# Second attention of a two-block transformer kernel: absorbed query matrix, norm factors behind the products, output layer in two halves

### What does this kernel compute?

```python
def latent_attention(q_lat, kv_lat, k_rope_raw, q_norm, w_q_up, kv_norm, w_kv_up):
    q = (rmsnorm(q_lat, q_norm) @ w_q_up).reshape(B, S, 8, 64 + 32)      # q_nope, q_rope
    q_rope = apply_rope(q[..., 64:], cos, sin)
    kv = (rmsnorm(kv_lat, kv_norm) @ w_kv_up).reshape(B, S, 8, 64 + 64)  # k_nope, v
    k_rope = apply_rope(k_rope_raw)                                      # one for all heads
    s = (q_nope . k_nope + q_rope . k_rope) * 96 ** -0.5
    return softmax(s) @ v

# in second_block
h = modulate(rmsnorm(x), sh_a, sc_a)                 # shifts and gates from c @ w_ada
qa, ka, va, q_lat, kv_lat, k_rope_raw = split(h @ w_in)
o_a = windowed_gqa(qa, ka, va, swa_sink)             # 8 query heads, 2 key heads, window 128
o_b = latent_attention(...)
mixed = concatenate([rmsnorm(o_a, out_norm_swa), rmsnorm(o_b, out_norm_mla)], -1)
x = x + g_a * (mixed @ w_out)
h = modulate(rmsnorm(x), sh_f, sc_f)
x = x + g_f * peer(h, ...)   # query layer, key scores, top 16 of 128 x 128, rows of two expert tables
return rmsnorm(x, final_norm)
```

### What was edited?

- **Query tiles.** Only four of the eight query tiles go through the ring. The other four are fetched from POOL's queue into the modulation slots as soon as all 48 modulation tiles are used, ahead of the late tiles. The rotations of the keys move behind the first four query tiles.
- **One matrix.** For each head the query up matrix (nope part) and the key up matrix are multiplied into one of 256 x 128 (`up_keys`), 16 products, before the key/value projections; ScalarE copies it out between its inputs. It takes the place of four of five warming products. The latent query, times its gain but without its norm factor, is multiplied with it, and the factor is applied to the result together with the scale. The rope queries are made and turned for all heads in two chunks of 128. The two latent chunks are folded twice, into two banks, so that ScalarE squares one while VectorE multiplies the other with the gain.
- **Order of scores.** Latent scores come right behind those of the window heads, the value products behind them, and then the transposes. Adding the band and taking the maximum is one instruction.
- **Output layer.** Four tiles for the windowed half, written as soon as units 0 and 1 are attended, and four for the latent half, each half with its own banks. The norm factors are per token, so they are applied to the wide sums: ScalarE scales the first half, VectorE scales the second and adds. The sum of squares for each token comes from a product with one column of ones.
- **Behind it.** The scale of the modulation is multiplied in before the norm factor is there. Key scores are read from PSUM. Three small operations in `find_experts` are merged or dropped.

The weight array `small` is 2560 columns instead of 3072.

```diff
-N_QK1, N_V1, N_OUT, N_KV2, N_Q2, N_QUERY, N_SUB = 13, 5, DC, 4, DC, 2 * DC, 2
+N_QK1, N_V1, N_OUT, N_KV2, N_Q2, N_QUERY, N_SUB = 13, 5, DC, 4, DC // 2, 2 * DC, 2
...
+            pool.wait_ge(s["ada_used"], N_ADA)
+            for i in range(DC - N_Q2):
+                pool.dma_start(q_tiles[:, i, :], weights_q[N_Q2 + i]).then_inc(s["q_tiles_landed"], 16)
             pool.wait_ge(s["tile_used"], T_KV2)
...
@@ ScalarE, behind every second input chunk of the opening
+                    act.wait_ge(s["up_keys_made"], q + 1)
+                    nc.scalar.activation(up_keys[:, up_keys_head(q):up_keys_head(q) + 3:2, :, :].rearrange("p h c n -> p h (c n)"),
+                                         up_keys_bank[q][:, :].rearrange("p (h n) -> p h n", h=2), ACT.Copy).then_inc(s["up_keys_set"], 1)
...
@@ TensorE, ahead of the opening
-            stay_warm(bank[5], 5)
+            def make_up_keys(q):
+                for i, c in itertools.product(range(2), range(QR_C)):
...
+                    ins = nc.tensor.matmul(up_keys_bank[q][:, (i * QR_C + c) * P:(i * QR_C + c + 1) * P],
+                                           weights_of("q_nope_t")[rows, (h // 2 * QR_C + c) * P:(h // 2 * QR_C + c + 1) * P],
+                                           weights_of("k_up_t")[rows, h // 2 * P:(h // 2 + 1) * P], start=True, stop=True)
+                ins.then_inc(s["up_keys_made"], 1)
+            pe.wait_ge(s["second_landed"], 2 * 16)
+            make_up_keys(0)
+            pe.wait_ge(s["rstd_set"], 4)
+            make_up_keys(1)
+            stay_warm(bank[3], 1)
+            pe.wait_ge(s["power_set"], 2)
+            make_up_keys(2)
+            make_up_keys(3)
...
@@ TensorE, behind the opening
+            pe.wait_ge(s["own_h_set"], 1)
+            pe.wait_ge(s["up_keys_set"], 4)
+            for c in range(N_Q2):
+                own_layer(T_Q2 + c, c, own_h, q_banks, WIDE_Q)
+            sum_squares(bank[6][:, 0:N2], [squares[:, 0, 0:N2]])
...
+            pe.wait_ge(s["q_tiles_landed"], 16 * (DC - N_Q2))
+            for c in range(N_Q2, DC):
+                own_product(q_tiles[:, c - N_Q2, :], c, own_h, q_banks, WIDE_Q).then_inc(s["q_tiles_used"], 1)
             stay_warm(bank[3], 1)
             pe.wait_ge(s["wide_q_set"], 2)
-            fold(bank[5], wide_q, range(Q_CHUNKS)).then_inc(s["q_folded"], 1)
-            stay_warm(bank[3], 1)
+            fold(bank[2], wide_q, (4, 5))
+            fold(bank[3], wide_q, (4, 5))
+            fold(bank[5], wide_q, range(4)).then_inc(s["q_folded"], 1)
...
+            for h in range(HEADS):
+                for c in range(QR_C):
+                    ins = nc.tensor.matmul(bank[0][:, h * OWN:(h + 1) * OWN], up_keys[:, h, c, :], v2_q[:, c, :], start=(c == 0), stop=(c == QR_C - 1))
+            ins.then_inc(s["q_abs_made"], 1)
             own_scores(0)
             own_scores(1)
...
+            own_scores(2)
+            own_scores(3)
...
             own_turn_probs(0)
             own_turn_probs(1)
             own_attend(0)
             own_attend(1)
+            own_turn_probs(2)
+            own_turn_probs(3)
+            pe.wait_ge(s["values_set"], 1)
+            pe.wait_ge(s["own_normed_set"], 1)
+            for c in range(4):
+                own_layer(T_OUT2 + c, c, mixed2, [bank[2], bank[3]], D, alone=True)
+            sum_half(0)
+            own_attend(2)
+            own_attend(3)
+            pe.wait_ge(s["own_normed_set"], 2)
+            for c in range(4, DC):
+                own_layer(T_OUT2 + c, c, mixed2, [bank[5], bank[6]], D, alone=True)
+                if c == 5:
+                    pe.wait_ge(s["rstd_set"], 8)
+                    sum_half(1)
+            stay_warm(bank[1], 1)
+            for side in range(2):
+                pe.wait_ge(s["wide_out_set"], side + 1)
+                ins = fold(bank[4], wide_out, range(4 * side, 4 * side + 4))
...
@@ VectorE
+            nc.vector.tensor_tensor(v2_q[:, :, :], bank[3][:, 4 * OWN:6 * OWN].rearrange("p (c n) -> p c n", n=OWN),
+                                    over_tokens(vcols("q_norm"), QR_C), ALU.mult).then_inc(s["latent_set"], 1)
...
+            nc.vector.scalar_tensor_tensor(out=q_abs[:, :, :], in0=bank[0][:, 0:N2].rearrange("p (h n) -> p h n", n=OWN), scalar=float(QK) ** -0.5,
+                                           in1=over_chunks(own_rstd, HEADS), op0=ALU.mult, op1=ALU.mult).then_inc(s["q_abs_set"], 1)
...
+                    step(nc.vector.tensor_tensor_reduce(score2[u][:, 0:N2], own_score_bank[u][:, 0:N2], cst2("band"), 1.0, LOWEST, ALU.add, ALU.max, highest))
+            def take_attended(half):
...
+                nc.vector.tensor_tensor(mixed2[:, chunks, :], attended_bank[half][:, 0:P].rearrange("p (c n) -> p c n", n=OWN),
+                                        over_tokens(vcols("out_norm")[:, chunks], 4), ALU.mult).then_inc(s["own_normed_set"], 1)
...
+            for side in range(2):
+                nc.vector.scalar_tensor_tensor(out=wide_out[:, at], in0=bank[5 + side][:, :], scalar=rstds[1][:, 1:2], in1=swa_out[:, at],
+                                               op0=ALU.mult, op1=ALU.add).then_inc(s["wide_out_set"], 1)
```

More of the change, by code:

```diff
@@ L1165, in own_layer @@
                     tile = late[:, t - T_LATE, :]
-                rows = slice(c % GROUPS * OWN, (c % GROUPS + 1) * OWN)
-                for b, at in zip(banks, range(0, n, 512)):
-                    ins = nc.tensor.matmul(b[rows, 0:min(512, n - at)], src[:, c, :], tile[:, at:min(at + 512, n)], start=(c < GROUPS), stop=(c >= DC - GROUPS))
-                ins.then_inc(s["tile_used"], 1)
+                own_product(tile, c, src, banks, n, alone).then_inc(s["tile_used"], 1)
             def fold(dst, wide, chunks):
@@ L1210, in own_scores @@
                 else:
-                    rows = slice(NOPE, QK)
                     for j in range(4):
@@ L1662, in turn @@
                 return nc.vector.tensor_tensor(dst, tmp0, tmp1, ALU.add)
-            rr = slice(NOPE, QK)
+            for u in range(2):
+                step(nc.vector.tensor_copy(score2[u][:, N2:N2 + 1], vcols("sinks2")[:, u:u + 1]))
+            dve.wait_ge(s["rot_done"], 1)
+            turn(kv2[:, KV_ROPE, :], kv2[:, KV_ROPE, :], bank[0][:, 0:N2], cst2("cos32"), cst2("sin32"),
+                 rope_tmp[:, 0, :], rope_tmp[:, 1, :]).then_inc(s["k_rope_set"], 1)
             dve.wait_ge(s["rstd_set"], 6)
```

297 lines of the change are left out of this document (151 added, 146 removed).

### Where does the old version spend its time?

How to read it: one execution, slowest core, us unless ns; L and a number is a source line. 1 busy time by engine, 2 the same in 40 slices (tenths; PEclk the granted TensorE clock), 3 DMA queues, 4 the chain that set the end, 5 groups by cost and what they waited for, 6 DMA issues and landing times.

```text
span 559.0 us, 8345 instructions; the slowest of 8 cores (545.1 to 559.0 us)
## 1 busy us (share of the span) xinstructions
PE 470.3 (84%) x3318; PEld 371.2 (66%) x3318; DVE 354.1 (63%) x729; ACT 212.1 (38%) x394; POOL 114.3 (20%) x149
## 2 busy tenths in 40 slices
PE   7999998999999899999989999989988400935555
PEld 3799985689699899999979999675444200201112
DVE  2665588667885787878677767871423868323452
ACT  5543349765364345454535444431312201000010
POOL 2113000010001111111111110400000687777400
PEclk8899999999999899999989999999669755886678
DMA  8889570049449899999989897799032699999980
GB/s 235 258 206 321 178 222 15 2 125 318 148 117 307 273 275 307 310 300 303 299 268 292 295 295 254 235 336 352 9 109 119 203 279 308 311 315 313 334 330 19
DMA packets 36584, 132.66 MB, mean 237 GB/s; under 512 B 4401, under 2 KB 4801, under 8 KB 36290
## 3 DMA queue, kind: packets, MB, share of 16 engines
q0 software_dynamic: 18688, 69.73, 38.6%
q1 hardware_dynamic: 17712, 62.35, 35.5%
q10 hardware_dynamic: 146, 0.06, 0.1%
HBM read 131.97 MB, written 0.15 MB: 236 GB/s over the span
## 4 chain that ended last, share of the span: by engine, by line
PE 59%; DMA 12%; POOL 11%; DVE 10%; issue 5%; ACT 3%; SPq 0%; ACTq 0%; DVEq 0%; POOLq 0%
PE psum L982 10%; PE psum L984 10%; PE psum L983 9%; POOL u_rows L572 6%; DMA ada_slots<-w_ada 5%; DMA u_rows<-up_experts,expert 4%; POOL v_rows L572 4%; PE psum L1138 4%; PE psum L1140 4%; PE psum L1139 4%; PE psum L1085 2%; PE psum L1168 2%; PE psum L1331 2%; PE psum L1071 2%; DMA vec<-vectors 2%
## 5 line engine op out<-in xcount | busy, mean ns | idle before, releaser
L982 PE MATMUL psum<-x_high,w_high 128*128 128x256 f32 (+1 forms) x536 | 153.9, 287 | 5.4 <-DVE x_low L1404 2.9
L984 PE MATMUL psum<-x_high,ring_low 128*128 128x256 f32 (+1 forms) x536 | 153.1, 286 | 0.0
L983 PE MATMUL psum<-x_low,w_high 128*128 128x256 f32 (+1 forms) x536 | 153.1, 286 | 0.0
L1364 DVE TENSOR_TENSOR ring_low<-ring,w_high 128x1024 fp32r<-128x1024 f32 x96 | 117.0, 1220 | 35.1 <-ACT w_high L644 35.0
L644 ACT ACTIVATE w_high<-ring 128x1024 fp32r<-128x1024 f32 x96 | 101.1, 1056 | 65.5 <-PE psum L984 36.4
L982 PEld LDWEIGHTS psum<-x_high,w_high 128*128 128x128 f32 x536 | 103.0, 192 | 8.6 <-issue 5.3
L984 PEld LDWEIGHTS psum<-x_high,ring_low 128*128 128x128 f32 x536 | 103.2, 193 | 0.0
L983 PEld LDWEIGHTS psum<-x_low,w_high 128*128 128x128 f32 x536 | 102.6, 191 | 0.1
L1331 PE MATMUL psum<-v_rows,weighted 128*32 128x512 f32 x128 | 48.1, 823 | 59.7 <-DMA v_rows<-down_experts,expert 33.7
L1395 DVE CUSTOM_DVE_ANT_0 ada_slots<-ada_slots,cond 128x1024 f32<-128x1024 f32 x48 | 58.7, 1222 | 26.7 <-DMA ada_slots<-w_ada 26.5
L1331 PEld LDWEIGHTS psum<-v_rows,weighted 128*32 128x32 f32 x128 | 11.1, 137 | 96.3 <-issue 52.9
(11 more groups left out here) (279 smaller groups left out, 606.9 us busy)
## 6 DMA issues: line engine op xcount, KB each, us to landing
ring<-weights SPq DMA_DIRECT2D x110, 512.0 KB, 6.9
ada_slots<-w_ada POOLq DMA_DIRECT2D x48, 512.0 KB, 6.9
late<-weights POOLq DMA_DIRECT2D x12, 512.0 KB, 12.4
ring<-weights_q SPq DMA_DIRECT2D x8, 384.0 KB, 5.6
small_sb<-small POOLq DMA_DIRECT2D x1, 1536.0 KB, 14.2
real_rows<-bias_line POOLq DMA_DIRECT2D x1, 1468.5 KB, 10.5
resid<-x_t SPq DMA_DIRECT2D x2, 544.0 KB, 9.4
consts<-const POOLq DMA_DIRECT2D x1, 856.5 KB, 7.3
```

The lines of the kernel that those rows point to most:

```text
L982: nc.tensor.matmul(b[:, 0:n], cut_cols(high, c), xh, start=(c == 0), stop=False)
L983: nc.tensor.matmul(b[:, 0:n], cut_cols(high, c), xl, start=False, stop=False)
L984: ins = nc.tensor.matmul(b[:, 0:n], cut_cols(low, c), xh, start=False, stop=(c == DC - 1))
L1364: nc.vector.tensor_tensor(ring_low[:, u % RING, :], ring[:, u % RING, :], w_high[:, u % HIGHS, :].bitcast(F32), ALU.subtract).then_inc(s[" ...
```

### How fast was the old version?

| | us |
|---|---|
| median of three runs | 563.15 |
| lowest, highest | 560.52, 587.92 |
| profiled execution, its device time | 560.82 |
| its span on core 2, first to last instruction | 559.0 |
| spans of the eight cores | 545.1 to 559.0 |
| TensorE busy | 470.3 (84%) |
| VectorE, ScalarE, POOL busy | 354.1, 212.1, 114.3 |

### What happened to the run time?

New time over old: 0.985, so faster.

The changed kernel took 554.07 us (median of four runs, 551.59 to 592.52) beside 562.06 us of the kernel before on the same chip; the ratio is 0.985, 95% interval 0.980 to 0.990. The longest executions, 587.92 and 592.52 us, are of a slower state in which the cores of one die show a lower granted clock; such executions are left out of every ratio, and no ratio is given where only one or two are left. The profiled execution of the changed kernel took 554.98 us, the span on its slowest core, core 7, was 553.2 us.

The account below looks back on a forecast made before the run. Bound by DMA-limited row fetches, left unchanged, and the 62.4 us serial chain before the expert list. Terms sum to 12.75, less 1.0 for stalls: 11.8 off 560.82 gives 549.0, 550 adding half of 2.3; range 544 to 556.

Parts of the forecast that it names:

- Part 1: Key/value end to fold: four query tiles fetched early, so no DMA wait; fold begins 6.3 us earlier.
- Fold: Fold of the latent chunks: done twice, 16 instructions instead of 12, costing 0.45 us.
- Products ahead of the scores: Between fold and first scores: new products take 5.7 us against 5.95, gaining 0.2 us.
- Part 3: First scores to the output fold's end: 8.2 us saved at full clock, 5.5 us after an allowance for the clock.
- The 2.7 us set aside for the clock: Scores to output: of 6.7 us extra at half clock, 2.7 lost, the clock returning in scores and value products.
- Part 4: Output to first expert list: work moved under a wait, a copy dropped, small operations merged; 1.2 us gained, bounds 0.7 and 1.4.
- Stalls: Whole chain: 1.0 us taken off the gain, as the strict order makes softmax hops wait behind value products.
- Fetch stretch and tail: From first expert list to end: fetches and the 18 us after them untouched, so an earlier list carries through whole.
- C: Rival: clock falls in the small products or between softmax steps, staying down until the output tiles; 553 to 554, chance 0.19.
- E: Rival: fewer warming products before the key/value projections, so 1.2 GHz until the list; slower, 567 us, chance 0.04.
- D: Rival: early query tiles arrive no earlier, sharing DMA queues with late tiles; 555 to 556 us, chance 0.08.
- B: Rival: the clock stays at 2.4 GHz, gaining 15.4 us; 545 to 546 us, chance 0.20.

Follow-up runs that it names:

- e15_values_behind_fold: Changed kernel with the value products moved from behind the latent scores to behind the fold, after one added warming product; one run 546.24 us.
- e1_unsplit: Changed kernel with the sum of the second half's squares moved behind the last output tile; ratio 0.986 to the kernel before.
- e13_warm_twice: Changed kernel with value products ahead of the fold replacing a warming product, and warming products added before the rotary query products and among the absorbed-query products; 549.92 and 547.23 us.
- e5_halves_together: Changed kernel with the second half's attention products moved ahead of the first output half; ratio 0.989 to the kernel before.
- e12_q_tiles_by_sync: Changed kernel with the four late query tiles issued from SP's queue ahead of the first output tile instead of from POOL; ratio 1.003 to the kernel before.

### Why was the prediction right and wrong?

The time is inside the range of 544 to 556 and the sign is right, but 554.07 lies outside the forecast's own spread of 548 to 553, and the gain of 11.8 us was 4 too many. Of the signs that the prediction named, the fold came (5.3 us behind the key/value end, for 5) and the fetch stretch (106.3 us; its tail took 20.2 for 18); the first scores came at 16.0 in place of 12.5 us and the list at 54.3, outside the 46 to 51. By its own steps, as differences of the medians in the table:

- **Part 1, 6.3 us**: 5.4. The fold begins at 5.29 where 5.14 was worked out. The mechanism and the cover are right (no wait on DMA on any core). The size was core 2's, whose tiles had come later (11.32) than the median core's (10.69).
- **Fold, -0.45**: -0.47.
- **Products ahead of the scores, +0.2**: -2.9, from 5.92 (18.04 less the fold's end, 12.12) to 8.8 (15.97 less 7.19). This is the first step that failed: the 32 absorbed-query instructions, put at 3.74 us, took 6.8 in the median (5.6 to 6.9). The price of 0.117 us for an instruction of 128x128 weights was right (3.66 us for 32 in e15_values_behind_fold), but it is one at full clock, and the clock falls ahead of or among them, for lack of the wide products that stood behind the fold and had been dropped (a warming product) or moved behind the scores (the value products). I had looked for the fall only behind them.
- **Part 3, +5.5**: +3.4, from 25.8 to 22.4. One term was mis-sized: "four output tiles 1.9" for the second half was 3.8, as the sum in their middle undoes the four side by side (e1_unsplit). And the start was core 2's 26.8, where the median core had 25.8. The 2.7 us set aside for the clock were near the mark, but by another way. On the four cores of e13_warm_twice that kept 2.4 GHz this piece took 18.2 us, with the split and without the value products; with the 1.7 us of these that is 19.9, an estimate, and the changed kernel took 2.5 more. (Less the 1.9 of the split it is 18.0, for the 18.6 worked out at full clock.) The clock did not fall behind the small products and come back in "the dense 6 us of scores and value products": it was down when the scores began and came back 10 to 17 us after its fall, in the last latent scores on two cores and in the value products on six. That the first half "runs under the second group's softmax" was wrong (e5_halves_together: 0.25 us). What part 3 did gain was not tried piece by piece; by the order of the rows it is the norm's series of copy, squares, factor and products, and the key products. Two sums of the prediction slipped here: its terms at full clock add up to 17.4 and not 17.2, and those at half clock to 7.7 and not 6.7.
- **Part 4, +1.2**: +1.6, from 17.53 to 15.95, a little above my bound of 1.4. The excess is a wait for weights that the prediction did not count. On cores 1 to 3 of the kernel before, where the query layer waited for none, this piece took 16.9 us, and 15.9 on six cores of the changed one: 1.0 gained. On cores 5 and 7 of the kernel before it took 19.2 and 18.5, as there the ring's last query-layer tiles landed up to 4 us after the layer began. The chain of core 5 before, beside the 3.81 us of core 2:

```profile
416.26 6.08 PE psum L1168 x32
```

  In the changed kernel the same 32 instructions take 3.7 to 3.8 us on seven cores and 4.3 on core 6. That the maxima cost no more from PSUM is shown by VectorE's timeline, core 2 of before and core 7 of after:

```profile
431.37 0.49 DVE L1761 MAX8 top_v<-keys_s 128x8 f32<-128x128 f32 x2 [3.82 <-ACT keys_s L866]
```
```profile
422.91 0.50 DVE L1842 MAX8 top_v<-psum 128x8 f32<-128x128 f32 x2 [3.40 <-PE psum L1374]
```

  The Trainium skill (VectorE: DVE Perf Modes, "The TRN2 errata") gives PSUM sources the larger fixed cost, by which my estimate was 0.4 us for six instructions. The trace does not agree: the two above show 0.01, and the four index instructions behind them take 0.65 us in place of 0.64.
- **Stalls, -1.0**: contained in the above, not seen apart. Sum measured: 5.4 - 0.5 - 2.9 + 3.4 + 1.6 = 7.0.
- **Fetch stretch and tail, 0**: list to end is 123.3 before and 124.2 after in the median, and 121.4 to 123.8 in the twelve other kernels, which all fetch alike. So it moves by a microsecond either way by itself; that the DMA gives back the gain is not borne out. On single cores it goes from 118 to 127, so it has a say in which core is the slowest: core 7 of the changed kernel has both the latest list (55.95) and the longest way from it (126.5). Core 2 of the kernel before has a middling 123.5; its projections end last (373.06) and its list is late (62.4).

Of the rivals, C (the clock falls in the small products and stays down until the output tiles, 553 to 554 us) comes nearest. It has the place of the fall; but the clock came back before the output tiles, 4 us before them on core 7, and C too priced the small products at full clock. That its time fits is in part luck: 3.1 us too little lost in the small products stand against 1.9 too much in part 3 and 1.0 for stalls. I had given it 0.19 against 0.49. The evidence was at hand: five cores of the kernel before lost the clock 11 to 12 us behind the fold's start, although a warming product and the value products stood among the small ones. I priced the small products at the level of the row that I had for them, without asking what that row's clock was owed to. E didn't come, nor did D: the fold starts at 5.29 on all eight cores. (Late tiles with one wait for all four, e12_q_tiles_by_sync, cost near 10 us at the list, not the 6 of D.) B came true on no core of the changed kernel; it did on four of e13_warm_twice and one of e15_values_behind_fold.

### What carries over to other kernels?

When products are moved, ask what they did for the clock where they stood: here 2 us of value products and a warming product, moved out from behind the fold, made the same 32 instructions cost 6.8 in place of 3.7 us. Where a wide product stands counts too: behind the fold it paid for itself, in the middle of the small products it came at the fall and was itself paid at half clock. And keep a wait out of a group of tiles that run side by side in the array, for the whole group is then paid twice.

### What did the hardware show unexpectedly?

- The granted clock falls although TensorE is counted busy: on six cores of e15_values_behind_fold it was busy without a pause for the 7 us before the fall, and in the changed kernel its one pause in the 5 us before was 0.41 us. In products of 128x128 weights and 32 columns the weight loads are then 333 ns each and the instructions follow one another at 0.214 us (13.70 / 64), at full clock at 0.114 (3.66 / 32).
- Once fallen in this stage it stayed at 1.2 GHz for 10.2 to 17.1 us in the changed kernel, through 4 us of latent scores that were busy all the time, and came back in the 512-column value products on six cores of eight, in the last of the latent scores on two.
- Two tiles take as long as four: 1.92 us for 8 instructions with a wait behind them, 1.94 for 16, when the four go to four different column groups without a wait between them.
